# Router logits from rows that are not yet normalised, rows of tokens finished in token order, and the third modulation group requested earlier

### What does this kernel compute?

```python
mod = (jax.nn.silu(c) @ ada_w + ada_b)[:, None, :]
sh1, sc1, g1, sh2, sc2, g2 = jnp.split(mod, 6, axis=-1)
...
x = x + g1 * mix
h = _rms(x, n2) * (1 + sc2) + sh2        # _rms: x * rsqrt(mean(x * x) + EPS) * g
...
logits = (h @ rw + rb).astype(jnp.float32)
top_v, top_i = lax.top_k(logits, TOP_K)
probs = jax.nn.softmax(top_v, axis=-1)
...
out = out + gates[:, e:e + 1] * _swiglu(h, wg[e], wu[e], wd[e])   # for each of 8 experts
...
x = x + g2 * f.reshape(b, s, d)
```

### What does the change do?

It has two parts. In layer 0, GpSimd asks for each group of the modulation matrix as soon as the products of the group before the last have read its buffer; the wait for the norm, the memset of zeros and the clearing of slots follow the third group's request. In layer 1, the router weights times the norm's gain (rwg) are made ahead; the logits are products of these with x, scaled by 1/rms afterwards; the part of the logits that comes from the shift (crb) is made ahead, at the first norm. hf is x times the gain, without 1/rms and shift; TensorE turns it into token order, and VectorE finishes each 128-token block of rows with one operation (times 1/rms of the token, plus the shift row) between the steps of ranking and placing. The rows go to DRAM from GpSimd's queue. The list of experts (eids) is made before the number of sweeps, the slab credit is given before the logits, and SyncE loads the first three slabs on eids alone. The diff, cut to its core:

```diff
@@ -51,6 +51,10 @@
 STRIP = P // STRIPS
 SCOLS = D // STRIPS
 QN = N // STRIPS
+SN = P + N - T
+RAW0 = 2 * P
+HT_JOB = (1, 2, 4, 5, 6)
+HT_ORDER = (0, 1, 4, 2, 3)
 EARLY = 5
 W1 = 15
...
@@ -477,25 +485,27 @@
             sp.wait_ge(sem("ring_open"), 1)
             for j in range(SLOTS):
                 sp.wait_ge(split_made[j], nr)
-            for n in range(NB + 1):
-                p, u = psj(jobs["ht", L - 1], n + 1)
-                sp.wait_ge(acc_free[p], u + 1)
-                sp.dma_start(h_rows[n * P:n * P + block_rows(n), :], hT[n][0:block_rows(n), :]).then_inc(sem("h_out"), 16)
-            sp.wait_ge(sem("order_made"), 1)
+            sp.wait_ge(sem("eids_made"), 1)
 
             def expert_slab(first, k):
                 sp.dma_start(ring(k % RING), wst[first + (ff + k), :, :]).then_inc(more_full[k % RING], 16)
 
+            def first_slabs(swept):
+                first = sp.value_load(eids[0:1, 0:1], min_val=0, max_val=(E - 1) * EXP_SLABS)
+                for k in range(AHEAD):
+                    sp.wait_ge(sem("slab_low"), swept * (E * EXP_SLABS) + (k + 1))
+                    expert_slab(first, k)
+
+            first_slabs(0)
+            sp.wait_ge(sem("order_made"), 1)
             n_sweeps = sp.value_load(sweeps[0:1, 0:1], min_val=1, max_val=3)
             with sp.Fori(0, n_sweeps) as c:
                 for place in range(E):
                     first = sp.value_load(eids[0:1, place:place + 1], min_val=0, max_val=(E - 1) * EXP_SLABS)
-                    for k in range(EXP_SLABS):
+                    for k in range(0 if place else AHEAD, EXP_SLABS):
                         sp.wait_ge(sem("slab_low"), c * (E * EXP_SLABS) + (place * EXP_SLABS + k + 1))
                         expert_slab(first, k)
-            for k in range(AHEAD):
-                sp.wait_ge(sem("slab_low"), n_sweeps * (E * EXP_SLABS) + (k + 1))
-                sp.dma_start(ring(k), wst[ff + k, :, :]).then_inc(more_full[k], 16)
+                first_slabs(c + 1)
 
 
         @block.gpsimd
...
@@ -565,19 +575,23 @@
                     pool.wait_ge(sem("M_made"), KT)
                     for j in range(2):
                         load_ada(pool, j, j)
-                    pool.wait_ge(sem("H_made"), 2 * KT)
-                    pool.memset(nothing[:], 0.0).then_inc(sem("nothing_made"), 1)
-                    pool.wait_ge(sem("nothing_made"), 1)
-                    with pool.Fori(1, GROUPS // 2) as i:
-                        for j in range(2):
-                            pool.wait_ge(sem("ada_product"), i * (2 * GRP) + (ADA + GRP * (j + 1) - 2 * GRP))
-                            load_ada(pool, i * 2 + j, j)
-                            for b in range(2):
-                                pool.dma_start(slots[bass.ds((i * 4 + (2 * j + b - 4)) * ZROWS, ZROWS), :]
-                                               .rearrange("(t p) d -> p t d", t=2),
-                                               nothing[0:ZROWS // 2, :].unsqueeze(1).broadcast_to([ZROWS // 2, 2, D])
-                                               ).then_inc(sem("cleared"), 16)
-
+                    for i in range(2, GROUPS):
+                        pool.wait_ge(sem("ada_product"), ADA + GRP * (i - 1))
+                        load_ada(pool, i, i % 2)
+                        if i == 2:
+                            pool.wait_ge(sem("H_made"), 2 * KT)
+                            pool.memset(nothing[:], 0.0).then_inc(sem("nothing_made"), 1)
+                            pool.wait_ge(sem("nothing_made"), 1)
+                        for b in range(2):
+                            pool.dma_start(slots[(2 * i + b - 4) * ZROWS:(2 * i + b - 3) * ZROWS, :]
+                                           .rearrange("(t p) d -> p t d", t=2),
+                                           nothing[0:ZROWS // 2, :].unsqueeze(1).broadcast_to([ZROWS // 2, 2, D])
+                                           ).then_inc(sem("cleared"), 16)
+
+            for n in HT_ORDER:
+                p, u = psj(jobs["ht", L - 1], HT_JOB[n])
+                pool.wait_ge(acc_free[p], u + 1)
+                pool.dma_start(h_rows[n * P:n * P + block_rows(n), :], hT[n][0:block_rows(n), :]).then_inc(sem("h_out"), 16)
             pool.wait_ge(sem("h_out"), 16 * (NB + 1))
             pool.wait_ge(sem("first_made"), 1)
             for t in range(2):
...
@@ -688,25 +702,48 @@
                                    start=first, stop=last)
                 return mm
 
+            def to_tokens(n):
+                rows = block_rows(n)
+                p = free_pair(jobs["ht", L - 1], HT_JOB[n])
+                for k in range(KT):
+                    mm = pe.transpose(ps[0:rows, 2 * p + k // 4, (k % 4) * P:(k % 4) * P + P],
+                                      hf[:, k, n * P:n * P + rows], ident)
+                mm.then_inc(acc_full[p], 1)
+
+            def shift_logits():
+
+                pe.wait_ge(sem("mod_made"), 4)
+                rw = [sm[:, S_RW + k * E:S_RW + k * E + E] for k in range(KT)]
+                for k in range(KT):
+                    pe.matmul(ps[:, 6, 0:E], mod[:, 1, 3 * KT + k, 0:1].broadcast_to([P, P]), rw[k], start=k == 0, stop=k == KT - 1)
+                for k in range(KT):
+                    mm = pe.matmul(ps[0:NS, 6, E:2 * E], mod[:, 1, 3 * KT + k, 1:9], rw[k], start=k == 0, stop=k == KT - 1)
+                mm.then_inc(sem("shift_done"), 1)
+
+            def raw_logits(k):
+                p, u = psj(jobs["wo", L - 1], k)
+                pe.wait_ge(acc_free[p], u + 1)
+                for j in range(STRIPS):
+                    pe.matmul(ps[STRIP * j:STRIP * j + STRIP, 6, RAW0:RAW0 + P], rwg[:, k, :], x[:, k, j * P:j * P + P],
+                              start=k == 0, stop=k == KT - 1)
+
+            def router_sums(k):
+                pe.wait_ge(sem("sq_made"), upto("sq_made", L - 1, KT + k + 1))
+                for j in range(STRIPS):
+                    mm = pe.matmul(ps[STRIP * j:STRIP * j + STRIP, 7, 0:SN], ones[:, 0:STRIP], sq[:, k, j * P:j * P + SN],
+                                   start=k == 0, stop=k == KT - 1)
+                return mm
+
             def experts(l):
 
-                def to_tokens(n):
...
-
-                for n in range(PAIRS):
-                    to_tokens(n)
                 pe.wait_ge(sem("chosen_made"), 1)
                 pe.matmul(ps[:, 7, 0:(NB + 2) * E], MSK, chosen[:].rearrange("p n e -> p (n e)"), start=True, stop=False)
                 for b in range(1, NB + 2):
                     mm = pe.matmul(ps[:, 7, b * E:(NB + 2) * E], ones, chosen[:, 0:NB + 2 - b, :].rearrange("p n e -> p (n e)"),
                                    start=False, stop=b == NB + 1)
                 mm.then_inc(sem("rank_done"), 1)
-                for n in range(PAIRS, NB + 1):
+                pe.wait_ge(sem("hfs_made"), upto("hfs_made", l, 2))
+                for n in HT_ORDER[2:]:
                     to_tokens(n)
...
@@ -863,6 +900,7 @@
 
                 if l:
                     scales_spread(l, 0, scale_bank(l, 0))
+                    shift_logits()
                 first_two(base["w1", l], jobs["w1", l], Hh, Hl, "H_made", upto("H_made", l, 0))
                 later_chunk(0)
                 later_chunk(1)
...
@@ -1158,29 +1196,49 @@
                     return strip_sums(sq[:, k, :], k == 0, k == KT - 1)
 
                 first_two(base["wo", l], jobs["wo", l], Hh, Hl, "M_made", upto("M_made", l, 0))
+                if l:
+                    pe.wait_ge(sem("rwg_made"), 2)
                 for k in range(2, KT):
                     product8(base["wo", l], jobs["wo", l], k, 0, Hh, Hl)
-                    square_sum(k - 2)
-                square_sum(KT - 2)
-                square_sum(KT - 1).then_inc(sem("norm_summed"), 1)
-                if l:
+                    if l:
+                        router_sums(k - 2)
+                    else:
+                        square_sum(k - 2)
+                if l == 0:
+                    square_sum(KT - 2)
+                    square_sum(KT - 1).then_inc(sem("norm_summed"), 1)
+                else:
+                    router_sums(KT - 2)
                     p = free_pair(jobs["ht", l], 0)
                     for t in range(2):
                         mm = pe.matmul(ps[:, 2 * p, t * P:t * P + P], ones, MSK, start=True, stop=t == 0)
                     pe.matmul(ps[:, 2 * p, P:2 * P], ones, ones, start=False, stop=True).then_inc(acc_full[p], 1)
-                    scales_spread(l, 1, scale_bank(l, 1))
-                    pe.wait_ge(sem("hfs_made"), upto("hfs_made", l, 2))
                     for k in range(KT):
-                        pe.wait_ge(sem("hf_made"), k + 1)
-                        for h in range(2):
-                            mm = pe.matmul(ps[0:E, 6 + h, 0:HN], sm[:, S_RW + k * E:S_RW + k * E + E],
-                                           hf[:, k, h * HN:h * HN + HN], start=k == 0, stop=k == KT - 1)
```

(201 more changed lines are left out.)

15 lines of the change are left out of this document (removed).

### What does the profiler show before the change?

One profiled execution on the slowest core, in us unless ns is written; L12 is line 12 of the kernel. 1 busy time (PEld: TensorE's weight loads), 2 busy tenths in 40 slices (PEclk: granted clock), 3 DMA queues, 4 the chain that ended last, 5 costly groups with the idle time before them and its releaser, 6 DMA issues.

```text
span 1949.7 us, 33246 instructions
## 1 busy us (share of the span) xinstructions
PE 1827.6 (94%) x13377; PEld 1636.5 (84%) x13377; DVE 991.8 (51%) x1369; ACT 819.5 (42%) x1204; POOL 113.6 (6%) x165
## 2 busy tenths in 40 slices
PE   6999999997999999998999999959999999999993
PEld 4888999996998999998889999937878878878872
DVE  4366552734322323334675527345485585585583
ACT  3346524323221122223465344235475475475471
POOL 1000010001010100000000100020000000000002
PEclk8999999998999999998999999979999999999995
DMA  9833245245767652224222343148587587587574
GB/s 375 345 107 103 82 139 193 86 152 197 244 223 241 213 206 88 79 86 152 75 91 88 134 162 122 44 161 327 184 322 264 180 335 262 179 337 260 180 286 142
DMA packets 96888, 362.92 MB, mean 186 GB/s; under 512 B 12196, under 2 KB 12228, under 8 KB 94976
## 3 DMA queue, kind: packets, MB, share of 16 engines
q1 hardware_dynamic: 65968, 241.07, 34.8%
q0 software_dynamic: 30800, 120.14, 17.2%
HBM read 310.80 MB, written 50.36 MB: 185 GB/s over the span
## 4 chain that ended last, share of the span: by engine, by line
PE 80%; DMA 7%; DVE 5%; ACT 3%; issue 2%; SPq 1%; POOL 0%; POOLq 0%; DVEq 0%; ACTq 0%
PE ps L636 45%; PE ps L765 16%; PE ps L783 9%; DMA xs<-slots 2%; PE ps L805 2%; DMA raw<-weights 1%; DMA slots<-Yo_large 1%; DMA g<-gates 1%; DMA first_ada<-weights 1%; SPq L456 1%; PE ps L745 1%; PE ps L1042 1%; PE ps L725 1%; DMA ada<-weights 1%; ACT scb L1439 1%
## 5 line engine op out<-in xcount | busy, mean ns | idle before, releaser
L636 PE MATMUL ps<-Hh,wh 128*128 128x260 f32 x2080 | 605.9, 291 | 12.4 <-DVE Hl L1870 6.9
L636 PE MATMUL ps<-Hl,wh 128*128 128x260 f32 x2080 | 594.5, 286 | 0.0
L636 PE MATMUL ps<-Hh,wl 128*128 128x260 f32 x2080 | 593.6, 285 | 0.0
L636 PEld LDWEIGHTS ps<-Hh,wh 128*128 128x128 f32 x2080 | 398.7, 192 | 33.1 <-issue 32.2
L636 PEld LDWEIGHTS ps<-Hh,wl 128*128 128x128 f32 x2080 | 399.0, 192 | 0.0
L636 PEld LDWEIGHTS ps<-Hl,wh 128*128 128x128 f32 x2080 | 398.5, 192 | 0.2
L1621 DVE TENSOR_TENSOR wl<-raw,wh 128x1024 fp32r<-128x1024 f32 x168 | 205.5, 1223 | 353.5 <-ACT wh L1247 353.1
L1247 ACT ACTIVATE wh<-raw 128x1024 fp32r<-128x1024 f32 x168 | 177.1, 1054 | 225.0 <-PE ps L636 221.9
L765 PE MATMUL ps<-further,XE 128*128 128x512 f32 (+1 forms) x840 | 190.4, 380 | 0.0
L765 PE MATMUL ps<-wh,XE 128*128 128x512 f32 (+1 forms) x592 | 182.7, 381 | 5.9 <-DVE XE L1735 5.9
L765 PEld LDWEIGHTS ps<-further,XE 128*128 128x128 f32 x840 | 147.5, 189 | 29.3
(11 more groups left out here) (381 smaller groups left out, 2614.9 us busy)
## 6 DMA issues: line engine op xcount, KB each, us to landing
raw<-weights SPq DMA_DIRECT2D x243, 512.0 KB, 3.5
more<-weights SPq DMA_DIRECT2D x192, 512.0 KB, 5.2
ada<-weights POOLq DMA_DIRECT2D x16, 1536.0 KB, 7.9
slots<-nothing POOLq DMA_DIRECT2D x28, 704.0 KB, 13.2
first_ada<-weights POOLq DMA_DIRECT2D x8, 2048.0 KB, 13.4
gates<-stage POOLq DMA_DIRECT2D x32, 260.0 KB, 2.7
first_ada<-weights SPq DMA_DIRECT2D x16, 512.0 KB, 16.2
g<-gates POOLq DMA_DIRECT2D x2, 3120.0 KB, 11.8
```

The lines of the kernel that those rows point to most:

```text
L636: mm = pe.matmul(out, w, v[:, cols], start=first and q == 0, stop=last and q == 2)
```

### What were the times without the change?

| | before |
|---|---|
| median of 3 runs | 1948.52 us (1947.06 to 1949.43) |
| profiled execution, its time | 1951.23 us |
| profiled execution, its span | 1949.7 us |
| TensorE matmuls busy | 1827.6 us, 94% |
| VectorE busy | 991.8 us, 51% |
| ScalarE busy | 819.5 us, 42% |
| GpSimd busy | 113.6 us, 6% |
| chain that ended last | PE 80%, DMA 7%, DVE 5%, ACT 3%, issue 2%, SyncE's queue 1% |

### Faster or slower?

New time over old: 0.9921, so faster.

The changed kernel takes 1931.2 us (median of 4 runs, 1930.0 to 1932.52) where the kernel before takes 1948.97 us (median of 4, 1947.06 to 1950.35): 17.8 us less by the medians. The ratio of the runs is 0.9921, with a 95% interval of 0.9905 to 0.9937, which is 15.4 us less (12.3 to 18.5). Thirteen later runs of the kernel before have a median of 1946.1 us, 14.9 us above the changed kernel, so 15.4 us is the better figure for what the change is worth.

A forecast was written before the change was run, and what follows sets the result against it. The prediction took TensorE to bound the kernel nearly everywhere, with the change acting on two places where it stands still. Its terms, 10 + 1 + 10 - 1, gave about 20 us less: 1928 us, range 1920 to 1938.

The forecast's parts named there:

- second term: Router, up to the expert loop's start: the loop was to start near 1308 us, a gain of 10 us.
- The wait in layer 0: Layer 0, third modulation group: requested earlier, it lands near 452 us; about 10 us, plus up to 2 us for 48 matmuls.
- Logits some 9 us earlier: Router: raw logits need x alone and run in narrow strips, so logits in token order come some 9 us earlier.
- The gather moves 3 to 4 us: Router: VectorE's finishing of four row blocks and the rows' writes leave the gather of xs only 3 to 4 us earlier.
- no longer crowd the gather: Before the expert loop: slabs first asked for at 1299.78 go out some 15 us earlier, clear of the gather.
- strongest way to the other side: Gather waits until 1325, third group lands no earlier, 3 us of TensorE work added: near 1953 us; slower at 0.03.
- The splitting in front of the rows' features: Before the expert loop: slabs sent some 15 us earlier, so their splitting no longer stands in front of XE, ended at 1317.99.
- The term for the router: Router to expert loop: the loop's start was put near 1308 us, a gain of 10 us.
- The shift's logits at 1 us: Layer 1's first norm: making the shift's part of the logits there was to cost about 1 us.

### Why was the prediction right in sum and wrong in its second term?

The main cause of the measured outcome (17.8 us less by the medians, 15.4 us by the ratio of the runs) is in layer 0. TensorE stood still for 9.4 us in front of the products of the third modulation group, since GpSimd asked for that group only behind the second norm and a memset; asked for earlier, it lands in time. With this alone put into the kernel before, 1946.1 us became 1935.94 us, a ratio of 0.9942 (0.9926 to 0.9959), which is 11.3 us.

**The wait in layer 0, forecast as 10 us plus up to 2 us for the slowed matmuls behind it, counted as 11 us: right.** From the last square of the norm to the end of the 48 matmuls behind the group's first product the traces show 37.6 us before and 25.4 us after, 12.2 us. The wait cost more than its own length, because the 48 matmuls ran at a granted clock of 0.71 and took 8.09 us where they take 5.93 us without the wait. The group was forecast to land near 452 us, just before TensorE needs it, with the 10.99 us that its transfer had taken before. It was asked for at 437.95 us, landed in 6.9 us, and was there some 7 us early; no DMA is left in the chain.

**Logits some 9 us earlier: right, 10.8 us.** The products with x itself, in strips of 32 columns, took 1.96 us for 64 instructions, where the products with the finished rows took 8.86 us for 32 (granted clock 1.00 and 0.81).

**The gather moves 3 to 4 us: too much, it moved 0.6 us.** Counted from the last output product it was issued after 30.43 us before and after 29.85 us with the change. Of the 10.8 us, 3.8 us went between logits and row numbers (12.1 us became 15.9 us: a finished block of rows, 1.19 us, is now in the chain, the list of experts and the number of sweeps, 2.3 us, are now made ahead of the row numbers, and the 20 products of the placement take 4.53 us where they took 2.99 us; the granted clock was 0.52 there, nearly all at the lower level of 1.2 GHz, and 0.85 before), and 6.5 us between row numbers and gather, where 1.0 us became 7.5 us.

**The step that failed: the expert slabs, asked for 15 us earlier, "no longer crowd the gather".** They were in the way of the rows' writes, which the gather must wait for, and still of the gather. Eleven slabs of 512 KB were asked for from 1269.28 us on and three more from 1282.85 us, the writes of the last two row blocks were issued at 1274.29 and 1275.48 us and the gather at 1284.87 us, the DMA engines moved a mean of 343 GB/s between 1269.3 and 1284.6 us and 415 GB/s while the gather was under way, and a block took 7.5 us to land. With eight slabs held until the gathered rows were in, a block took 5.7 us, the gather 5.57 us in the place of 8.64 us, and the kernel took 1925.59 us where the changed kernel took 1931.2 us. With the slabs left and the writes moved to another engine's queue, the time stayed at 1931.46 us. So what else the DMA engines carry delays the rows, and not the queue that issues them. The Trainium skill says in "DMA: Bandwidth & Descriptors", section "Queues, rings and completion order", that each DMA engine takes turns between its queues packet by packet; these runs fit it, in that a change of queue gave nothing and fewer loads beside the writes gave 5.6 us; the turns themselves no run shows.

The slabs are not the whole of it. With eight of them held, the gather still went out 3.9 us behind the row numbers, where it was 1.0 us before the change and 7.5 us with it. The writes themselves are later too, since VectorE now finishes the rows between its other steps: the last write went out 4.5 us ahead of the row numbers before (1292.4 and 1296.93 us) and 1.9 us ahead with the change (1275.48 and 1277.40 us). How much of the 3.9 us is this and how much the three slabs that still load, no run separates. The forecast had named a gather that waits behind the early slabs and the rows' writes as the strongest way to the other side, at a chance of 0.03 for a slower kernel; that wait came, at a smaller size, and the gain in layer 0 outweighed it.

**The splitting in front of the rows' features: right, and most of what the router kept.** From the landed rows to the first matmul of the expert loop 9.6 us became 5.6 us, since the first three slabs are split by 1285 us, before the rows land at 1294.8 us. The term for the router was 10 us; the loop started 5.2 us earlier after the last product (50.7 us became 45.5 us).

**The shift's logits at 1 us: 0.4 us. Not foreseen: a loss in layer 1 before the router.** The router's part alone, with the old request in layer 0, gave only 2.7 us (0.4 to 5.1). In all four traces with it the read-back of the mixer's gates from DRAM in layer 1 took 12.3 to 12.4 us where it took 10.9 and 11.05 us without it, and the 336 matmuls behind it 41.9 to 43.0 us where they took 40.4 us, in their first 5 us at a granted clock of 0.50 to 0.67 where it was 1.00. From the 48 matmuls in layer 0 to the last output product of layer 1 the four traces are 1.7 to 3.8 us longer than the one of before. What lengthens the read-back stays open; no run separates it.

The forecast of 1928 us was 3.2 us low, and that it came so close is partly luck. The gain was forecast at 20 us; the stretches of the traces give some 15 us, 12.2 us in layer 0 (forecast 11), 5.2 us from the router to the loop's start (forecast 10) and 2.2 us lost in layer 1 (forecast 1), and the ratio gives 15.4 us. The forecast was taken off a kernel before that ran at 1948.5 us; its thirteen later runs have a median of 1946.1 us.

### What carries over to other kernels?

Follow an earlier result to the transfer that it releases, and ask what else will be in the DMA engines at that time: loads that are merely ready to be sent can take back most of what was gained in front of a write on the critical path. Here the logits came 10.8 us earlier, and holding back the loads that were not needed first was worth 6.9 us at the start of the expert loop. A request for a buffer should hang on the read that frees the buffer, and on nothing else that happens to stand in front of it in the same queue's program. When a wait goes away, count the slowed matmuls behind it too: here 2.2 us on top of 9.4 us.

### What did the runs show of the hardware that was not expected?

A 512 KB write from SBUF to DRAM took 7.5 us to land (median of four) with eleven 512 KB loads asked for around it and 5.7 us with three; the gather in the chain behind them, with three more loads asked for in the first case, took 8.64 and 5.57 us. The 1536 KB modulation group took 10.99 us to land in the kernel before, where GpSimd's writes of zeros were issued right behind it (453.88 us), and 6.9 us when asked for earlier, without them; what made the difference was not tested. Moving the writes from GpSimd's queue to ScalarE's changed neither the time of the kernel (1931.46 and 1931.2 us) nor that of the gather (8.69 and 8.64 us). A read-back of the mixer's gates that was longer by 1.2 to 1.5 us went with 336 matmuls behind it that took 1.5 to 2.6 us more. In the ten microseconds in which these matmuls begin (the windows start at the same place of the program in each trace) TensorE was busy 8.30 to 8.57 us and the granted clock was 0.74 to 0.85 in the four kernels with the router's part, and 9.54 and 9.85 us at 1.00 in the two without. Just ahead of them it stood idle for 1.70 us in the changed kernel and for 0.46 us in the one with the earlier modulation request alone:

```profile
1173.86:1183.86 10.00, 8.57 (x59) 7.98 (x58) 7.15 (x10) 5.79 (x9) 0.00 (x0) 0.84 0.48 163
```

```profile
1162.17:1172.17 10.00, 9.54 (x79) 8.95 (x78) 7.92 (x12) 4.33 (x7) 0.00 (x0) 1.00 0.47 166
```

The first is the kernel with the router's part alone, the second the one with the earlier modulation request alone. Behind the length of the window stands TensorE's busy time; the number before the last two is the granted clock.
